# Attention and recurrent stage: the remainders of the weight tiles are made on GpSimd instead of VectorE

### What is the reference?

```python
def fox_mixer(h, w_in, b_f, w_out):
    proj = h @ w_in
    q, k, v, fl = jnp.split(proj, [D, 2 * D, 3 * D], axis=-1)
    ...
        logits = jnp.einsum('bhqd,bhkd->bhqk', qi, k).astype(jnp.float32) * scale
        logits = logits + (cqi[..., :, None] - c[:, :, None, :])
        ...
        p = jax.nn.softmax(logits, axis=-1)
        return jnp.einsum('bhqk,bhkd->bhqd', p.astype(v.dtype), v)
    ...
    return o @ w_out

def hgrn2_mixer(h, w_in, lb, onorm_g, w_out):
    """HGRN2: S_t = diag(f_t) S_{t-1} + (1-f_t) i_t^T, o_t = S_t^T q_t, chunkwise."""
    proj = h @ w_in
    q, fl, i, g = jnp.split(proj, 4, axis=-1)
    q = jax.nn.silu(q).astype(jnp.float32)
    f = lb + (1.0 - lb) * jax.nn.sigmoid(fl.astype(jnp.float32))
    ...
```

### Which lines change?

In the two stages GpSimd makes the remainders of the tiles from the fourth on (index n = 3), those of the first tile of the stage that follows included; those of the first three stay on VectorE. GpSimd waits for the third remainder before its first, so that the count of finished remainders keeps its order. GpSimd's sums of squares for the next norm now stand behind its last remainder.

```diff
-    def run(self, pool=None, after_load=None, side=None, lead=None, tail=None, following=()):
+    def run(self, pool=None, after_load=None, side=None, lead=None, tail=None, following=(), rests_on_pool=False):
...
-            if tail:
+            if tail and not rests_on_pool:
                 tail.tail_pool(p)
...
-                if (n + 1 < count or following) and not late:
+                if (n + 1 < count or following) and not late and not (rests_on_pool and n >= 2):
                     ring.rest(dve, n0 + n + 1)
...
-                    if late and following and i == 1:
+                    if late and following and i == 1 and not rests_on_pool:
                         ring.rest(dve, n0 + n + 1)
+
+        if rests_on_pool:
+            @block.gpsimd
+            def _(p):
+                p.wait_ge(*ring.lo_ready(n0 + 2))
+                for n in range(3, count + 1):
+                    ring.rest(p, n0 + n)
+                tail.tail_pool(p)
...
-        dense.run(after_load=forget_rows, side=a, lead=lead, tail=after, following=following)
+        dense.run(after_load=forget_rows, side=a, lead=lead, tail=after, following=following, rests_on_pool=True)
...
-        dense.run(side=r, lead=lead, tail=after, following=following)
+        dense.run(side=r, lead=lead, tail=after, following=following, rests_on_pool=True)
```

### Where does the old version spend its time?

How to read it: one execution, slowest core, us unless ns; L and a number is a source line. 1 busy time by engine, 2 the same in 40 slices (tenths; PEclk the granted TensorE clock), 3 DMA queues, 4 the chain that set the end, 5 groups by cost and what they waited for, 6 DMA issues and landing times.

```text
span 3477.2 us, 41718 instructions
## 1 busy us (share of the span) xinstructions
PE 3346.0 (96%) x17328; PEld 2396.2 (69%) x17328; DVE 1652.5 (48%) x2514; ACT 1151.3 (33%) x1798; POOL 95.3 (3%) x79
## 2 busy tenths in 40 slices
PE   8999998999989989998999999999999999999998
PEld 6668875444448767876444438776888888778887
DVE  4664542112136664553121225435766674576665
ACT  4553322010125553232101015443533353443333
POOL 0000000000001000000000000000100010010000
PEclk9999998999999999998999999999999999999999
DMA  6122256999973112245999992321222222122222
GB/s 188 43 61 76 69 183 273 426 427 427 427 299 123 50 55 71 76 141 223 424 427 427 427 388 79 99 85 49 87 96 97 97 85 86 61 73 97 97 97 73
DMA packets 274938, 616.63 MB, mean 177 GB/s; under 512 B 10864, under 2 KB 210320, under 8 KB 225600
## 3 DMA queue, kind: packets, MB, share of 16 engines
q1 hardware_dynamic: 274224, 613.65, 46.5%
q10 hardware_dynamic: 528, 0.32, 0.0%
HBM read 609.71 MB, written 4.23 MB: 177 GB/s over the span
## 4 chain that ended last, share of the span: by engine, by line
PE 83%; DVE 7%; DMA 4%; ACT 3%; issue 2%; POOL 0%; SPq 0%; POOLq 0%; DVEq 0%; ACTq 0%
PE bank L458 17%; PE bank L2357 17%; PE bank L460 16%; PE bank L459 16%; DMA expert_w<-in_w_exp_up 4%; PE bank L2338 3%; DVE w_lo L207 1%; PE bank L1524 1%; PE bank L1501 1%; ACT w_hi L199 1%; PE bank L2392 1%; DVE raw_lo L643 1%; PE bank L2761 1%; DVE h_plain L702 1%; PE bank L2393 1%
## 5 line engine op out<-in xcount | busy, mean ns | idle before, releaser
L458 PE MATMUL bank<-h_hi,w_hi 128*128 128x512 f32 x1784 | 708.4, 397 | 7.3 <-DVE w_lo L207 5.4
L460 PE MATMUL bank<-h_hi,w_lo 128*128 128x512 f32 x1784 | 695.7, 390 | 0.0
L459 PE MATMUL bank<-h_lo,w_hi 128*128 128x512 f32 x1784 | 695.5, 390 | 0.0
L207 DVE TENSOR_TENSOR w_lo<-w_raw,w_hi 128x2048 fp32r<-128x2048 f32 (+2 forms) x209 | 423.9, 2028 | 187.7 <-ACT w_hi L199 187.2
L2357 PE MATMUL bank<-expert_w,gathered 128*64 128x512 f32 x2016 | 447.0, 598 | 9.9 <-DMA expert_w<-in_w_exp_up 9.9
L199 ACT ACTIVATE w_hi<-w_raw 128x2048 fp32r<-128x2048 f32 (+2 forms) x209 | 355.5, 1701 | 235.7 <-PE bank L460 202.9
L458 PEld LDWEIGHTS bank<-h_hi,w_hi 128*128 128x128 f32 x1784 | 335.2, 188 | 95.3 <-issue 17.2
L460 PEld LDWEIGHTS bank<-h_hi,w_lo 128*128 128x128 f32 x1784 | 335.0, 188 | 71.5
L459 PEld LDWEIGHTS bank<-h_lo,w_hi 128*128 128x128 f32 x1784 | 335.5, 188 | 69.0 <-issue 1.9
L2357 PEld LDWEIGHTS bank<-expert_w,gathered 128*64 128x64 f32 x2016 | 144.1, 138 | 294.7 <-issue 288.7
L973 DVE TENSOR_TENSOR x<-x,bank 128x512 f32<-128x512 f32 x256 | 165.4, 682 | 129.9 <-PE bank L460 129.5
(11 more groups left out here) (435 smaller groups left out, 4770.3 us busy)
## 6 DMA issues: line engine op xcount, KB each, us to landing
expert_w<-in_w_exp_up SPq DMA_DIRECT2D x64, 2048.0 KB, 21.5
expert_w<-in_w_exp_down SPq DMA_DIRECT2D x64, 2048.0 KB, 24.7
expert_w<-in_w_exp_gate SPq DMA_DIRECT2D x62, 2048.0 KB, 22.9
w_raw<-in_ffn_w_up SPq DMA_DIRECT2D x44, 1024.0 KB, 4.9
w_raw<-in_w_branch_gate SPq DMA_DIRECT2D x64, 512.0 KB, 3.8
w_raw<-in_w_in SPq DMA_DIRECT2D x22, 1024.0 KB, 5.1
w_raw<-in_ffn_w_down SPq DMA_DIRECT2D x22, 1024.0 KB, 4.8
w_raw<-in_hgrn_w_in SPq DMA_DIRECT2D x16, 1024.0 KB, 5.2
```

Of the source, the lines that this page charges most:

```text
L207: dve.tensor_tensor(self.w_lo[n % 2][:, 0:e], self.raw[n % self.RAW][:, 0:e], self.w_hi[n % 2][:, 0:e].bitcast(F32), ALU.subtract).then_in ...
L458: pe.matmul(out, st[0], mv[0], start=(j == 0), stop=False)
L459: pe.matmul(out, st[0], mv[1], start=False, stop=False)
L460: last = pe.matmul(out, st[1], mv[0], start=False, stop=(j == len(g.steps) - 1))
```

### What were the times without the change?

| | us |
|---|---|
| median of 3 runs | 3479.05 (3475.24 to 3479.62) |
| profiled execution, its own time | 3479.27 |
| span of its profile | 3477.2 |
| TensorE busy | 3346.0 (96%) |
| VectorE busy | 1652.5 (48%) |
| ScalarE busy | 1151.3 (33%) |
| GpSimd busy | 95.3 (3%) |
| chain that ended last | TensorE 83%, VectorE 7%, DMA 4%, ScalarE 3% |

### What did the forecast say?

The prediction took TensorE to bound both stages. Losses of 8 us (recurrent) and 6 us (attention), less 5 us regained, made about 9 us slower: 3488 us, range 3469 to 3510.

### Did it help?

Change in run time: +0.62%.

The kernel with the change took 3499.58 us (median of 4 runs, 3498.49 to 3502.43) against 3479.34 us before: a ratio of 1.0062, 95% interval 1.0044 to 1.0079, so 20 us slower. The profiled execution took 3502.43 us, its span is 3500.3 us.

What follows compares the result with a forecast made beforehand.

Steps and rivals of the forecast that it cites:

- A GpSimd subtraction of 2,048 columns takes 4.4 us: Both stages: a moved remainder should take GpSimd 4.4 us, estimated from 1.09 us for 512 columns.
- A hit holds VectorE for up to 4.4 us, 2 us later than the old remainder did: VectorE's normalising and recurrence work, all in SBUF: each hit holds it up to 4.4 us, against 2.28 before.
- Four head groups at 2 us, 8 us in the recurrent stage: Recurrent stage: operands that already come late come some 2 us later in each of four head groups, 8 us lost.
- TensorE rarely waits directly for the remainder: Both stages: the remainder is there some 6.3 us into a tile of 11.2 us, so TensorE rarely waits for it.
- 12 attention tiles at 0.5 us, 6 us, against 5 us regained: Attention stage loses 0.5 us at each of 12 tiles, 6 us; the sum sets 5 us regained against the losses.
- The way to the other side: Engines hardly disturb each other, most waits for VectorE go: about 3469 us; chance of faster by over 0.2%: 0.17.

### Why was the prediction right in direction and too small?

**The main cause.** VectorE operations that read both operands from SBUF stand still while GpSimd's subtraction, which reads SBUF too, runs: 3.98 and 4.96 us instead of 0.74 and 0.69 us, until GpSimd is done. In the recurrent stage, where nearly all of the loss lies, nine operations were held so, all on the way to operands that TensorE waits for. With GpSimd at the same places filling a spare buffer for 5.0 us without reading SBUF, the kernel took 3480.4 us, 0.02% over before (interval -0.08% to +0.12%), where with the change it took 3499.6 us, 0.62% over. TensorE's waits for the recurrence work behind them went from 14.9 us to none, and its clock stood at half for 6.8 us instead of 23.8. So nearly all of the 20 us hang on the standstill. The Trainium skill states it in "SBUF — State Buffer", section "Who interferes with whom": a VectorE instruction with two SBUF inputs contends with a GpSimd instruction that reads SBUF, not with one that only writes it. The runs here agree on both halves: 4.96 us beside a subtraction, 0.69 us beside fills.

**"A GpSimd subtraction of 2,048 columns takes 4.4 us": right.** It took 4.6 us, twice VectorE's 2.29.

**"A hit holds VectorE for up to 4.4 us, 2 us later than the old remainder did": the hold right, the 2 us too small.** An operation was held until GpSimd was done, about 3.2 to 4.3 us beyond its own time, and twice in each head group: once at the scaling of the outputs or the running sums, once more at the operands. The 2 us took off the 2.28 us for which the old remainder would have held the same operations. But at the operands nothing was to be taken off: before, VectorE made that remainder behind them, while GpSimd starts it in their midst, as soon as ScalarE has rounded the tile.

**"Four head groups at 2 us, 8 us in the recurrent stage": the term that was mis-sized.** The stage lost 22 us. TensorE's waits for VectorE's recurrence work rose by 6.7 us (8.2 to 14.9), which is near the 8; that is in part luck, as the hits were twice as many and about twice as late as forecast: the nine operations were held for some 35 us beyond their own times, and TensorE had other work for most of that. The rest are two costs that the sum put at nothing: 6.3 us of waits for GpSimd's remainders, and some 9 us (an estimate) of clock. TensorE's clock stood at half (1.2 GHz) for 23.8 us of the stage in place of 3.4, in stretches that each begin during a wait of over 2 us or within 1.5 us of its end. Eight matmuls took 1.91 us in such a stretch where they had taken 1.06.

**"TensorE rarely waits directly for the remainder": wrong in the recurrent stage.** It waited 2.1 us at the first tile of three head groups, 6.3 us together. ScalarE takes logarithms and roots there ahead of its rounding, which ended only some 2.6 us before TensorE came to the tile: enough for VectorE's 2.29 us, not for 4.57. But this was not the main cost. With these three remainders back on VectorE, the waits for GpSimd were gone, and the kernel still took 3495.7 us: the waits for VectorE grew from 14.9 to 19.8 us instead.

**"12 attention tiles at 0.5 us, 6 us, against 5 us regained": right in the balance, wrong in the places.** With the attention stage alone changed, the kernel took 3478.57 us against 3478.72 before. Normalising took up to 3.8 us in single operations there as well, but TensorE's waits came to 13.6 us against 13.7: those for the turned probabilities fell by 5.9 us, as others grew. The likely reason, which no run has tried by itself, is that VectorE no longer waits for ScalarE's rounding. The attention stage just paid its own way.

**The way to the other side, that the engines hardly disturb each other: did not happen.** But even with GpSimd only writing in the recurrent stage, where the recurrence's two-operand operations were not disturbed, the kernel was not faster than before. There the 8.2 us of waits for VectorE did go, and 7.6 us of waits for the tile that GpSimd was to finish and 3.4 us more of half clock came. The 3469 us given for that case had counted the first and left out the others.

### What carries over to other kernels?

An idle GpSimd is not a free second VectorE. In this kernel every VectorE operation of the recurrence with two SBUF operands that began during a GpSimd subtraction waited for its end (3.98 to 5.02 us instead of 0.68 to 0.74), and so did the softmax's scaling inside SBUF (up to 3.8 us); one with an operand in PSUM did not (0.69 us). Before work is moved there, look at what VectorE runs in the same microseconds and whether TensorE waits for it; in the attention stage here the move cost nothing. Look also at when the moved work will now start: an engine of its own starts it as soon as its input is there, not at the place it had in the old queue. Cutting the subtraction into four shortened each standstill (1.6 to 1.8 us) but lengthened GpSimd's work (5.0 to 6.6 us in place of 4.6), and the kernel gained nothing by it (3498.1 us).

### What did the runs show of the hardware?

- GpSimd waits in the same way when VectorE starts first: a subtraction that began 0.05 us after a VectorE scan of 1.22 us took 5.59 us instead of 4.59.
- Small operations are held as well: a VectorE copy of 8 columns inside SBUF took 1.25 us beside the four-piece subtractions, 0.17 alone. Such a copy was held by GpSimd's fills, too, which only write: 1.02 us, until the fill of 0.95 us ended.
- A GpSimd fill of 1,024 columns took 0.95 us, and a subtraction of 2,048 took 4.59: per column 0.93 and 2.2 ns.
- With the change TensorE had seven waits of over 2 us in the recurrent stage. During six of them, or within 1.5 us of their end, a half-clock stretch of 3.4 or 6.8 us began; with one of 2.12 us none did.
